# Finding 256 keys per query by counting scores bit by bit, in place of 32 rounds of MAX8

## The chip, the cores and the metric

The kernel runs on one core of a Trainium2 chip, as one launch. The metric is device time in microseconds of that core. VectorE, ScalarE, TensorE, GpSimd and the DMA queues each have an in-order instruction queue of their own, and the kernel ties them together with semaphores written by hand.

## The reference

Three blocks follow one another on x of 1024 positions by 1024 channels: the first mixes convolutions and neighbourhood attention, the second is the one that is changed here, the third mixes window attention, a gated linear attention and a state-space branch. In the second block three branches run on one projection: sparse attention A, gated units B, and difference attention C, each gated and summed, and an MLP follows. What the change touches is how A picks its keys: for each query a score over all keys, and the 256 best of those that are not in the future.

```python
def dsa_attention(q, k, v, q_idx, k_idx, w_idx):
    top_k = min(TOPK_MAX, n_keys // 4)          # 256
    def block(i):                               # 128 queries at a time
        ...
        dots = jnp.einsum('bqhd,bsd->bqhs', qib, k_idx).astype(jnp.float32) * idx_scale
        score = jnp.einsum('bqh,bqhs->bqs', wb.astype(jnp.float32) * w_scale, jax.nn.relu(dots))
        score = jnp.where(causal[None], score, -jnp.inf)
        _, sel = lax.top_k(score, top_k)
        ...
        logits = jnp.where(valid[:, :, None, :], logits, NEG)
        p = jax.nn.softmax(logits, axis=-1).astype(v.dtype)
        return jnp.einsum('bqhk,bqkhd->bqhd', p, vg)

def diff_attention(q, k, v, lam, lambda_init, subln_g):
        ...
        logits = jnp.einsum('bqhcd,bshcd->bhcqs', qb, k).astype(jnp.float32) * scale   # scale = 32 ** -0.5
        p = jax.nn.softmax(logits, axis=-1)
        a = p[:, :, 0] - lam * p[:, :, 1]
```

## The kernel before

The 1024 positions are 8 tiles of 128 queries. Tile i sees (i + 1) x 128 keys. Tiles 0 and 1 have at most 256 keys, so a search is needed for tiles 2 to 7 alone, with 384, 512, 640, 768, 896 and 1024 keys. No key is gathered: `s.notsel` holds a one for each key that was not picked, and L2209 adds it times -1e30 to the attention scores of that tile.

Block 2's mix (`mix2`, the functions ending in `_mix2`) starts with the projections that the search and the difference attention need. From about 1119 us three strands of work are woven together, and the same weave is written for each engine:

- the search: `pe_index2`, `act_index2`, `dve_index2` and `index` in `pool_mix2`. Per tile and per 512 keys TensorE makes four products, ScalarE takes their Relu (L2293), VectorE adds them up with weights (L2077, L2079). Then VectorE does 32 rounds of MAX8 (the eight largest of each row, L2092) and MATCH_REPLACE8 (these eight overwritten with -3e38, L2094); what differs from the scores afterwards has been picked (L2098).
- attention: `*_diff2`, the difference attention of 8 tiles with 4 heads each, and behind it `*_attend2`, the sparse attention. Per head: scores on TensorE, their maximum on VectorE (L2112 and its scaling L2114; L2212), Exp with a running sum on ScalarE (L2310, L2373), for the difference the combination of two softmaxes on VectorE (L2127, L2129, L2131), transposes on TensorE (L368), copies out of PSUM on ScalarE (L1831), products with the values. At each tile's end VectorE scales the output (L2147 to L2157 with a root on GpSimd, or L2237) ahead of another transpose.
- beside them: `*_filler2` (the gated units and the projections of queries, keys and values of A; L2190, L2194), then the 24 gate projections (`pe_gates`, `act_gates`). Each of these steps is some three or six matmuls; one gate is 16 steps, and its two halves are copied out by ScalarE at L765. The weights of these projections are split in two parts ahead of use, by ScalarE (L514) and GpSimd (L522).

Each strand is a generator that yields at the end of a step. `both(a, b, ratio)` runs `ratio` steps of b for each of a. The weave is `both(search, both(attention, beside, R2), R1)` with R1 = 2.3 and R2 = 2.0, so each search step is followed by 2.3 steps of the beside strand, and for each two of these there is one attention step. `rest(n)` holds n steps' place on an engine that has nothing to do in them; each engine has to count the same number of steps, since the PSUM banks are handed out in that order. A score unit of 512 keys is one step and each round of MAX8 and MATCH_REPLACE8 is one, 208 in all. The attention strand may not start a tile's sparse scores ahead of its search: `selected` yields until the flag `("index", i)` is set.

Three PSUM banks (`p.pg`) are handed around among index products, transposes and gates; TensorE waits for the copy that frees a bank before it fills it.

Of the kernel before, what the change touches and what calls it, by code (L numbers as in the profile page):

```python
# [16 lines left out]
NEG = -1.0e30  # L17
# [390 lines left out]
def rest(n):  # L408
    for _ in range(n):
        yield  # L410
# [1299 lines left out]
LAMBDA_INIT = 0.2  # L1710
OFF = [sum(range(1, i + 1)) * 128 for i in range(9)]

# [41 lines left out]
def mix2(p, s, c2):  # L1754
# [3 lines left out]
    s.kiT = p.sb(c2, [128, S])  # L1758
    s.notsel = p.sb(c2, [128, 36 * 128], BF16)
    s.rb = [p.sb(c2, [128, 512]) for _ in range(2)]  # L1760
    s.score, s.work = [p.sb(c2, [128, S]) for _ in range(2)]
    s.P1 = [p.sb(c2, [128, S]) for _ in range(2)]
# [6 lines left out]
    s.iw = sm[:, 0:32].rearrange("p (t h) -> p t h", h=4)  # L1769
    s.m8, s.rms4, s.mx, s.lam = sm[:, 32:40], sm[:, 40:44], sm[:, 44:52], sm[:, 64:66]  # L1770
    s.s1, s.s2, s.rat, s.amx, s.asum = [p.sb(c2, [128, 8]) for _ in range(5)]
# [5 lines left out]
    s.sqd = p.sb(c2, [128, 256])  # L1777
    s.kn = s.work[:, :].rearrange("p (t c) -> p t c", c=128)
    s.t_c = [p.expect(f"y{i}") for i in range(6)]
# [92 lines left out]

R1, R2 = 2.3, 2.0

# [12 lines left out]

def index_chunks():

    return [(i, k0, min(512, (i + 1) * 128 - k0)) for i in range(2, NT) for k0 in range(0, (i + 1) * 128, 512)]  # L1890


def pe_index2(p, s, T, flags):
    T.wait_ge(*s.U["iq", 1, 1].free)
    T.wait_ge(*s.U["kt", 1].free)
    for i, k0, m in index_chunks():
        for h in range(4):
# [6 lines left out]
        if k0 + m == (i + 1) * 128:  # L1904
            yield from rest(32)
            flags.add(("index", i))
            yield


# [109 lines left out]
def dve_mix2(p, s, V, Vd, Vf):  # L2019
# [27 lines left out]
    for t in range(NT):  # L2047
        v.tensor_scalar(s.kn[:, t, 0:64], s.kn[:, t, 0:64], s.kmv[:, t, 0:1], s.score[:, t:t + 1],
                        ALU.subtract, ALU.mult).then_inc(*V.step())
        V.own()  # L2050
        v.tensor_copy(s.kn[:, t, 64:128], s.kn[:, t, 0:64]).then_inc(*V.give(s.s_knormed))
    for name, dst in (("cq", s.cqT), ("ck", s.ckT)):
        for c in range(2):
            u = s.U[name, c, 0]
            V.wait_ge(*u.full)
            v.tensor_copy(half(dst, c, 0), u.x[:, :]).then_inc(*V.free(u))
    for t in range(0, NT, 2):
# [7 lines left out]


def dve_index2(p, s, V, flags):
    v = V.e
    V.wait_ge(*s.U["kt", 1].full)
    n = 0  # L2070
    for i, k0, m in index_chunks():
        for h in range(4):
            r, sc, wt = s.rb[n % 2][:, 0:m], s.score[:, k0:k0 + m], s.iw[:, i, h:h + 1]
# [9 lines left out]
        nk = (i + 1) * 128  # L2083
        if k0 + m < nk:
            continue
        dg = s.score[:, nk - 128:nk]
        V.own()
        v.tensor_tensor(dg, dg, p.tri[:, :], ALU.add).then_inc(*V.step())
        src = s.score
        for r in range(32):  # L2090
            V.own()
            v.max(s.m8, src[:, 0:nk]).then_inc(*V.step())  # L2092
            V.own()
            v.match_replace(s.work[:, 0:nk], s.m8, src[:, 0:nk], -3.0e38).then_inc(*V.step())  # L2094
            src = s.work
            yield
# [105 lines left out]
def dve_attend_scores(p, s, V, n):  # L2202
# [3 lines left out]
    if i < 2:  # L2206
        v.tensor_tensor(x[:, nk - 128:nk], x[:, nk - 128:nk], p.tri[:, :], ALU.add).then_inc(*V.step())
    else:
        v.scalar_tensor_tensor(x[:, 0:nk], s.notsel[:, OFF[i]:OFF[i] + nk], NEG, x[:, 0:nk],  # L2209
                               ALU.mult, ALU.add).then_inc(*V.step())  # L2210
# [35 lines left out]
def act_mix2(p, s, A, Ad, Af):  # L2246
# [17 lines left out]
    for name, dst in (("cq", s.cqT), ("ck", s.ckT)):  # L2264
        for c in range(2):
            closed(p, A, act_splits)
            u = s.U[name, c, 1]
            A.wait_ge(*u.full)
            a.activation(half(dst, c, 1), u.x[:, :], ACT.Copy).then_inc(*A.free(u))
            closed(p, A, act_splits)  # L2270
# [14 lines left out]
def act_index2(p, s, A, flags):  # L2285
    n = 0
    for i, k0, m in index_chunks():
        for h in range(4):
            u = s.U["index", i, k0, h]
# [4 lines left out]
            n += 1  # L2294
        yield
        if k0 + m == (i + 1) * 128:
            yield from rest(32)
            flags.add(("index", i))
            yield


def act_diff_scores(p, s, A, n):
    nk = (n // 4 + 1) * 128
    for c in range(2):
# [3 lines left out]
        if n >= 2:  # L2308
            A.wait_ge(*(s.K["diff_p", n - 2] if c else s.p1_done[n - 2]))
        A.e.activation((s.P2 if c else s.P1)[n % 2][:, 0:nk], u.x[:, 0:nk], ACT.Exp, bias=m, scale=32.0 ** -0.5,  # L2310
                       accum_out=(s.s2 if c else s.s1)[:, n % 8:n % 8 + 1]).then_inc(*A.free(u))
# [90 lines left out]
def pool_mix2(p, s, G, Gd, Gf):  # L2402
    G.all_of(s.begin)
    G.all_of(s.t_c)
    G.e.affine_select(out=s.wsT[:, :, :], in_=s.wsT[:, :, :], compare_op=ALU.is_ge, fill=0.0, base=0,
                      pattern=[[0, 4], [1, 128]], channel_multiplier=-1).then_inc(*G.give(s.s_ws))
    for half_of_ki in range(2):
        closed(p, G, pool_splits)
    G.wait_ge(*s.K["kmv"])
    pool_root(p, G, s.score[:, 0:8], s.kmv[:, :, 1], 1.0, 1e-6).then_inc(*G.give(s.s_kroot))  # L2410
    for half_chunk in range(14):
# [3 lines left out]
    def index():  # L2415
        for i, k0, m in index_chunks():
            yield
            if k0 + m == (i + 1) * 128:
                yield from rest(32)
                flags.add(("index", i))  # L2420
                yield

# [1773 lines left out]
```

## Time and profile before

| | us |
|---|---|
| median of 3 runs | 4049.48 |
| lowest and highest | 4046.31, 4059.98 |
| the profiled execution | 4041.11 |
| its span, first to last instruction | 4039.4 |

The page's first part gives each engine's busy time, its second part the span in 40 slices of 101 us. The changed work lies in slices 12 to 19:

```profile
PE   6998988878988888898899999999889998899999
PEld 3486555558876656566788889998877886697779
DVE  1003445844077878872433333334644435213422
ACT  3002223233142332223322121113333232141331
```

Each digit is the busy share of a slice in tenths. A busy TensorE is one whose pipeline has something in it, at whatever clock; the clock it was granted is a column of the table by stage. The waits view says for each idle time which instruction's semaphore came last.

### The profile page before, as it was taken

To read this page: it belongs to the slowest core of one execution; us is meant where nothing else is said; L and a number is where in the kernel's file an instruction comes from. 1 tells how busy PE (TensorE), PEld (TensorE's weight loads), DVE (VectorE), ACT (ScalarE), POOL (GpSimd) and SP (SyncE) were. 2 spreads that over 40 slices of the span, in tenths; PEclk is the share of its full clock that TensorE was granted. 3 is DMA by queue.
4 is the path that set the end of the run, shared out by engine and by line. 5 is a ranking of instruction groups with operands and counts; after the bars stand their busy time and mean duration, and the time that the engine had idled before them with its cause. 6 is when DMAs were issued, how large, how long until landed. Compare 5 with 4: busy or idle time off the path is not lost. (4 is left out here: it accounts for less than half of the span.)

```text
span 4039.4 us, 48769 instructions
## 1 busy us (share of the span) xinstructions
PE 3664.8 (91%) x20616; PEld 2955.0 (73%) x20616; DVE 1760.8 (44%) x3004; ACT 1070.1 (26%) x1983; POOL 644.9 (16%) x527
## 2 busy tenths in 40 slices
PE   6998988878988888898899999999889998899999
PEld 3486555558876656566788889998877886697779
DVE  1003445844077878872433333334644435213422
ACT  3002223233142332223322121113333232141331
POOL 0000000002121101102311111113321112221441
PEclk9999998988898989999999999999999999999999
DMA  6111000022110111112511111111111111111242
GB/s 225 31 32 62 11 21 1 1 94 67 37 32 22 35 40 52 45 44 89 182 53 53 42 53 42 43 53 53 50 39 53 43 47 43 41 50 53 92 147 96
DMA packets 224730, 229.08 MB, mean 57 GB/s; under 512 B 11633, under 2 KB 181761, under 8 KB 224385
## 3 DMA queue, kind: packets, MB, share of 16 engines
q1 hardware_dynamic: 210688, 200.79, 16.0%
q10 hardware_dynamic: 13824, 25.17, 1.6%
q8 instruction: 163, 2.67, 0.3%
q14 instruction: 55, 0.44, 0.0%
HBM read 188.18 MB, written 37.75 MB: 56 GB/s over the span
## 5 line engine op out<-in xcount | busy, mean ns | idle before, releaser
L356 PE MATMUL pg<-t,t 128*128 128x256 f32 (+3 forms) x8024 | 1531.6, 345 | 70.5 <-ACT t L765 19.1
L356 PEld LDWEIGHTS pg<-t,t 128*128 128x128 f32 (+1 forms) x8024 | 1237.2, 197 | 265.7 <-issue 77.6
L356 PE MATMUL pg<-t 128*128 128x256 f32 (+7 forms) x5642 | 1221.6, 371 | 82.9 <-POOL t L2711 18.9
L356 PEld LDWEIGHTS pg<-t 128*128 128x128 f32 (+3 forms) x5642 | 870.6, 194 | 295.4 <-issue 162.5
L522 POOL TENSOR_TENSOR t<-t,t 128x1024 fp32r<-128x1024 f32 (+2 forms) x129 | 303.6, 2362 | 1188.4 <-ACT t L514 1188.3
L356 PEld LDWEIGHTS po<-t 128*128 128x128 f32 (+3 forms) x2734 | 372.4, 192 | 70.0 <-issue 30.8
L356 PE MATMUL po<-t 128*128 128x64 f32 (+5 forms) x2734 | 401.1, 296 | 8.9 <-DVE t L1298 8.9
L368 PE MATMUL pg<-t 128*128 128x128 f32 x1196 | 197.4, 299 | 176.8 <-DVE t L2131 33.0
L368 PEld LDWEIGHTS pg<-t 128*128 128x128 f32 x1196 | 152.0, 153 | 264.4 <-issue 109.3
L356 PE MATMUL po<-t,t 128*128 128x512 f32 (+2 forms) x1448 | 293.0, 352 | 0.9 <-ACT t L765 0.9
L356 PEld LDWEIGHTS po<-t,t 128*128 128x128 f32 (+1 forms) x1448 | 229.1, 190 | 42.6 <-issue 7.6
L687 POOL TENSOR_SCALAR t<-t 128x1 f32<-128x1 f32 (+3 forms) x107 | 38.0, 355 | 1349.3 <-ACT t L656 877.2
L356 PE MATMUL pss<-t 64*128 64x256 f32 (+10 forms) x1248 | 219.0, 417 | 22.7 <-DMA t<-in_w_ada_dram 21.6
L356 PEld LDWEIGHTS pss<-t 64*128 64x128 f32 (+4 forms) x1248 | 107.9, 173 | 130.0 <-issue 111.6
L2711 POOL TENSOR_TENSOR t<-t 128x512 fp32r<-128x512 f32 x64 | 82.8, 1293 | 620.6 <-ACT t L2693 620.6
L2092 DVE MAX8 t<-t 128x8 f32<-128x384 f32 (+5 forms) x192 | 170.7, 889 | 3.1
L2094 DVE MATCH_REPLACE8 t<-t 128x384 f32<-128x384 f32 (+5 forms) x192 | 168.2, 876 | 0.0
L514 ACT ACTIVATE t<-t 128x1024 fp32r<-128x1024 f32 (+2 forms) x129 | 132.4, 1041 | 112.4 <-DMA t<-in_w_out_dram 42.7
L2661 DVE TENSOR_TENSOR t<-t,pg 128x256 f32<-128x256 f32 x192 | 80.2, 420 | 149.4 <-PE pg L356 149.4
L2649 DVE TENSOR_TENSOR t<-t 128x512 f32<-128x512 f32 x64 | 44.3, 692 | 229.5 <-ACT t L2689 229.5
L2679 ACT ACTIVATE t<-t 128x1024 fp32r<-128x1024 f32 x64 | 66.3, 1051 | 218.8 <-PE po L356 218.1
L2639 DVE TENSOR_TENSOR t<-t 128x1024 fp32r<-128x1024 f32 x64 | 85.7, 1343 | 54.0 <-ACT t L2679 54.0
(364 smaller groups left out, 2521.7 us busy)
## 6 DMA issues: line engine op xcount, KB each, us to landing
t<-in_w_in_dram SPq DMA_DIRECT2D x100, 512.0 KB, 4.0
t<-in_w_ff_dram SPq DMA_DIRECT2D x32, 1024.0 KB, 5.4
gates_between<-t ACTq DMA_DIRECT2D x96, 256.0 KB, 2.0
t<-gates_between SPq DMA_DIRECT2D x96, 256.0 KB, 2.7
t<-in_w_in_dram SPq DMA_DIRECT2D x15, 1024.0 KB, 5.3
t<-in_w_ada_dram SPq DMA_DIRECT2D x12, 1024.0 KB, 5.5
t<-in_x_dram SPq DMA_DIRECT2D x16, 512.0 KB, 9.4
t<-in_w_out_dram SPq DMA_DIRECT2D x8, 1024.0 KB, 9.0
```

The lines of the kernel that those rows point to most:

```text
L356: ins = T.e.matmul(out, a, b, start=start and i == 0, stop=stop and i == n - 1, skip_group_check=True)
L368: ins = T.e.transpose(u.x[:, n * 128:n * 128 + 128], b, p.ident[:, :])
L514: A.e.activation(p.high[:, i, 0:n], p.raw[:, i, 0:n], ACT.Copy).then_inc(*A.give(p.s_whigh))
L522: G.e.tensor_tensor(p.low[:, i, 0:n], p.raw[:, i, 0:n], p.high[:, i, 0:n].bitcast(F32), ALU.subtract).then_inc(*G.give(p.s_wlow))
L687: G.e.tensor_scalar(out, sums, 1.0 / n, eps, ALU.mult, ALU.add).then_inc(*G.step())
L2092: v.max(s.m8, src[:, 0:nk]).then_inc(*V.step())
L2094: v.match_replace(s.work[:, 0:nk], s.m8, src[:, 0:nk], -3.0e38).then_inc(*V.step())
L2639: v.tensor_tensor(lo, w.w[:, :, (i % 2) * n:(i % 2) * n + n], hi.bitcast(F32), ALU.subtract).then_inc(*V.give(s.s_split))
L2649: v.tensor_tensor(b, b, b, ALU.mult).then_inc(*V.step())
L2661: v.tensor_tensor(xs, xs, u.x[:, 0:256], ALU.add).then_inc(*V.free(u))
L2679: a.activation(mlp_part(s, i)[0], w.w[:, :, (i % 2) * n:(i % 2) * n + n], ACT.Copy).then_inc(*A.give(s.s_high))
L2711: G.e.tensor_tensor(half(s.al, c, h), s.tmp[n % 2], half(s.ah, c, h).bitcast(F32), ALU.subtract).then_inc(*G.give(s.s_act))
```

## The change

The search for the 256th largest score of each query is made by bisecting over the bits of a float. Where at least 256 scores are not negative the threshold is sought among positive numbers; otherwise scores and the threshold are taken with the other sign and the count is adjusted (`sign`, `least`). A positive float's bits order like its value, so 31 bits are tried from the highest down: the trial value is the threshold so far with one more bit set (an OR on int32), the scores at or above it are counted for all keys of a row with one TENSOR_SCALAR that has a sum output, and the bit is kept where the count suffices (a compare and a predicated copy).

Tiles 2, 3 and 4 make batch 0, tiles 5, 6 and 7 batch 1. In batch 0 VectorE counts all three tiles of a bit. In batch 1 VectorE counts tile 5, and ScalarE sums Sign(trial - score) for tiles 7 and 6; VectorE waits for both sums ahead of the compare. After the last bit, tiles 6 and 7 get one more count on VectorE, which tells ties from larger scores. Then `dve_picked` marks for each tile what is below the threshold, and of the scores equal to it those beyond the 256th in order of position (a running sum by TENSOR_TENSOR_SCAN).

Besides: each score unit of one head is now a step, so the search has 40 + 2 x 104 = 248 steps, and R1 is 1.75. Each tile has a score buffer of its own, and `notsel` of a tile lies in the score buffer of the tile before. GpSimd writes the constants with 43 memsets of one column each at the start of the mix. The factor 32 ** -0.5 of the difference attention moves from the maximum (L2114) and the Exp to the copies of the queries out of PSUM.

```diff
-R1, R2 = 2.3, 2.0
+R1, R2 = 1.75, 2.0
...
+def picking(batch, flags):
+
+    yield from rest(2 + 31 * len(batch))
+    for i in batch:
+        yield from rest(2)
+        flags.add(("index", i))
+        yield
...
-        src = s.score
-        for r in range(32):
-            V.own()
-            v.max(s.m8, src[:, 0:nk]).then_inc(*V.step())
-            V.own()
-            v.match_replace(s.work[:, 0:nk], s.m8, src[:, 0:nk], -3.0e38).then_inc(*V.step())
-            src = s.work
-            yield
...
-        v.tensor_tensor(s.notsel[:, OFF[i]:OFF[i] + nk], s.score[:, 0:nk], s.work[:, 0:nk],
-                        ALU.is_equal).then_inc(*V.step())
...
+def dve_count(s, V, x, i, than, op):
...
+    V.e.tensor_scalar(q.unread[x][k % 2][:, 0:(i + 1) * 128], s.sc[i][:, :], than, 0.0, op, ALU.add,
+                      accum_out=q.count[:, i - 2:i - 1]).then_inc(*V.step())
...
+    if x == 0:
+        for b in range(30, -1, -1):
+            V.own()
+            for i in batch:
+                dve_count(s, V, x, i, q.trial[:, i - 2:i - 1], ALU.is_ge)
+                if i < batch[-1]:
+                    yield
+            V.own()
+            v.tensor_tensor(q.taken[:, g], q.count[:, g], q.least[:, g], ALU.is_ge).then_inc(*V.step())
+            dve_taken(q, V, g, b)
+            yield
+    else:
+        for b in range(30, -1, -1):
+            V.own()
+            dve_count(s, V, x, 5, q.trial[:, 3:4], ALU.is_lt)
+            yield
+            yield
+            V.own()
+            V.wait_ge(*q.s_signs.at(2 * (31 - b)))
+            v.tensor_tensor(q.taken[:, g], q.count[:, g], q.most, ALU.is_le).then_inc(*V.step())
+            dve_taken(q, V, g, b)
+            yield
...
+def dve_taken(q, V, g, b):
+
+    V.own()
+    V.e.copy_predicated(q.P[:, g], q.taken[:, g], q.trial[:, g]).then_inc(*V.step())
+    V.own()
+    if b:
+        dve_trial(q, V, g, b - 1)
...
+def act_signs(s, A, flags):
...
+    for b in range(31):
+        A.wait_ge(*q.s_trial.at(31 + b + 1))
+        for i in (7, 6):
...
+            A.e.activation(q.unread_signs[n % 2][:, 0:(i + 1) * 128], s.sc[i][:, :], ACT.Sign,
+                           bias=q.trial[:, i - 2:i - 1], scale=-1.0, accum_out=q.count[:, i - 2:i - 1]
+                           ).then_inc(*A.give(q.s_signs))
+            n += 1
+            yield
+        yield
...
+def dve_picked(s, V, x, flags):
...
+        v.tensor_scalar(sc, sc, q.sign[:, c:c + 1], None, ALU.mult).then_inc(*V.step())
+        V.own()
+        dve_count(s, V, x, i, T, ALU.is_gt)
+        counted = V.prev
+        v.tensor_scalar(tie, sc, T, None, ALU.is_equal).then_inc(*V.step())
...
+        v.tensor_tensor_scan(rank, tie, tie, 0.0, ALU.add, ALU.max).then_inc(*V.step())
+        yield
+        V.own()
+        v.scalar_tensor_tensor(tie, rank, need, tie, ALU.is_gt, ALU.mult).then_inc(*V.step())
+        V.own()
+        v.scalar_tensor_tensor(s.notsel[i][:, :], sc, T, tie, ALU.is_lt, ALU.add).then_inc(*V.step())
         flags.add(("index", i))
...
-        V.own()
-        v.tensor_scalar(m, m, 32.0 ** -0.5, None, ALU.mult).then_inc(*V.step())
```

## Rows read from the trace of the kernel before

**Rows 1.** The page: span, and busy time of each engine

```profile
span 4039.4 us, 48769 instructions
...
PE 3664.8 (91%) x20616; PEld 2955.0 (73%) x20616; DVE 1760.8 (44%) x3004; ACT 1070.1 (26%) x1983; POOL 644.9 (16%) x527
```

**Rows 2.** By stage: length; busy PE, PEld, DVE, ACT, POOL; clock; DMA; GB/s

```profile
1119.00:1307.00 188.00, 155.28 (x901) 127.42 (x900) 148.82 (x393) 73.81 (x148) 38.04 (x40) 0.89 0.10 26
1307.00:1556.00 249.00, 210.15 (x1070) 156.43 (x1068) 208.31 (x388) 78.64 (x150) 26.76 (x19) 0.92 0.13 38
1556.00:1791.00 235.00, 207.40 (x908) 146.75 (x907) 211.72 (x297) 68.28 (x143) 26.70 (x12) 0.95 0.17 50
1791.00:1883.00 92.00, 88.53 (x441) 67.62 (x441) 15.30 (x16) 26.14 (x43) 11.96 (x5) 1.00 0.17 55
```

**Rows 3.** TensorE's waits, 1119 to 1883: us in total, times, longest

```profile
PE pg L368 <- DVE t L2131: 33.0, 19, 3.3
PE pg L356 <- ACT t L765: 19.4, 16, 4.2
PE pg L368 <- DVE t L2237: 15.3, 5, 6.1
PE pg L368 <- DVE t L2157: 14.6, 6, 4.4
```

**Rows 4.** Groups by line, VectorE, 1119 to 1883: count, busy, mean ns, idle before

```profile
L2092 DVE MAX8 t<-t 128x8 f32<-128x384 f32 (+5 forms) x192 | 170.7, 889 | 3.1
...
L2094 DVE MATCH_REPLACE8 t<-t 128x384 f32<-128x384 f32 (+5 forms) x192 | 168.2, 876 | 0.0
...
L2094 DVE MATCH_VALUE_LOAD t<-t 128x8 f32 x192 | 17.7, 92 | 6.6
...
L2114 DVE TENSOR_SCALAR t<-t 128x1 f32<-128x1 f32 x64 | 9.8, 153 | 2.2
...
L2127 DVE RECIPROCAL t<-t 128x1 f32<-128x1 f32 x32 | 4.9, 154 | 0.0
```

**Rows 5.** The same by form, 1119 to 1900

```profile
L2112 DVE TENSOR_REDUCE t<-pss 128x1 f32<-128x1024 f32 x8 | 9.8, 1225 | 0.3
...
L2112 DVE TENSOR_REDUCE t<-pss 128x1 f32<-128x384 f32 x8 | 4.5, 558 | 0.3
...
L2131 DVE SCALAR_TENSOR_TENSOR t<-t 128x640 f32<-128x640 f32 x4 | 3.5, 885 | 0.1
...
L2077 DVE TENSOR_SCALAR t<-t 128x384 f32<-128x384 f32 x2 | 0.8, 420 | 5.1 <-ACT t L2293 5.1
...
L2077 DVE TENSOR_SCALAR t<-t 128x128 f32<-128x128 f32 x1 | 0.3, 285 | 2.9 <-ACT t L2293 2.9
```

**Rows 6.** The same by form, whole run

```profile
L3910 DVE TENSOR_TENSOR_SCAN t<-t 128x1024 f32<-128x1024 f32 x2 | 4.5, 2280 | 0.0
...
L3199 DVE TENSOR_SCALAR t<-t 128x4 f32<-128x4 f32 x16 | 2.6, 162 | 0.0
```

**Rows 7.** Groups by form, GpSimd, 1119 to 1883

```profile
L522 POOL TENSOR_TENSOR t<-t,t 128x1024 fp32r<-128x1024 f32 x35 | 83.4, 2388 | 527.4 <-ACT t L514 527.4
```

**Rows 8.** Line L2180: shortest, median and longest duration in ns, first and last start

```profile
L2180 DVE TENSOR_SCALAR t<-t x8: 380/406/2470, 1164.2 to 1199.1; 128x256 f32<-128x256 f32 x8
```

**Rows 9.** Groups by form, ScalarE, 1119 to 1900

```profile
L2310 ACT ACTIVATION_READ_ACCUMULATOR t<-pss,t 128x1 f32 x64 | 12.3, 193 | 0.0
...
L2310 ACT ACT_TABLE_LOAD x8 | 10.3, 1283 | 0.1
...
L2310 ACT ACTIVATE t<-pss,t 128x1024 f32<-128x1024 f32 x8 | 8.9, 1116 | 21.2 <-DVE t L2114 21.2
```

**Rows 10.** Groups by form, GpSimd, whole run

```profile
L4186 POOL MEMSET const-float32-0.0<- 128x1 f32 x1 | 0.1, 99 | 0.3 <-issue 0.3
```

**Rows 11.** Timelines of GpSimd and TensorE around 1000 us: start, length

```profile
1001.59 2.35 POOL L522 TENSOR_TENSOR t<-t,t 128x1024 fp32r<-128x1024 f32 x1 [2.92 <-ACT t L514]
...
990.70 65.60 PE L356 MATMUL pg<-t,t 128*128 128x68 f32 x288 [5.14 <-POOL t L522]
```

More of the change, by code:

```diff
@@ L1710 @@
 LAMBDA_INIT = 0.2
-OFF = [sum(range(1, i + 1)) * 128 for i in range(9)]
+TOP = 256
+BATCHES = ((2, 3, 4), (5, 6, 7))
 def host_tb(rpb):
@@ L1758, in mix2 @@
     s.kiT = p.sb(c2, [128, S])
-    s.notsel = p.sb(c2, [128, 36 * 128], BF16)
     s.rb = [p.sb(c2, [128, 512]) for _ in range(2)]
-    s.score, s.work = [p.sb(c2, [128, S]) for _ in range(2)]
+    select_buffers(p, s, c2)
     s.P1 = [p.sb(c2, [128, S]) for _ in range(2)]
@@ L1777, in mix2 @@
     s.sqd = p.sb(c2, [128, 256])
-    s.kn = s.work[:, :].rearrange("p (t c) -> p t c", c=128)
+    s.kn = s.P1[0][:, :].rearrange("p (t c) -> p t c", c=128)
     s.t_c = [p.expect(f"y{i}") for i in range(6)]
@@ L1885, in selected, with index_units @@
         yield from until(flags, ("index", n // 4))
-def index_chunks():
-    return [(i, k0, min(512, (i + 1) * 128 - k0)) for i in range(2, NT) for k0 in range(0, (i + 1) * 128, 512)]
+def picking(batch, flags):
[4 more added lines that the diff above has]
+        yield
+def index_units(batch):
+    return [(i, k0, min(512, (i + 1) * 128 - k0), h) for i in batch for k0 in range(0, (i + 1) * 128, 512)
+            for h in range(4)]
 def pe_index2(p, s, T, flags):
@@ L1895, in pe_index2 @@
     T.wait_ge(*s.U["kt", 1].free)
-    for i, k0, m in index_chunks():
-        for h in range(4):
+    for batch in BATCHES:
+        for i, k0, m, h in index_units(batch):
             hp = 64 * (h % 2)
@@ L1902, in pe_index2 @@
                ).then_inc(*T.fill(u))
-        yield
-        if k0 + m == (i + 1) * 128:
-            yield from rest(32)
-            flags.add(("index", i))
             yield
+        yield from picking(batch, flags)
 def pe_diff_scores(p, s, T, n):
@@ L2055, in dve_mix2 @@
             V.wait_ge(*u.full)
-            v.tensor_copy(half(dst, c, 0), u.x[:, :]).then_inc(*V.free(u))
+            if name == "cq":
+                v.tensor_scalar(half(dst, c, 0), u.x[:, :], 32.0 ** -0.5, None, ALU.mult).then_inc(*V.free(u))
+            else:
+                v.tensor_copy(half(dst, c, 0), u.x[:, :]).then_inc(*V.free(u))
     for t in range(0, NT, 2):
@@ L2070, in dve_index2 @@
     n = 0
-    for i, k0, m in index_chunks():
-        for h in range(4):
-            r, sc, wt = s.rb[n % 2][:, 0:m], s.score[:, k0:k0 + m], s.iw[:, i, h:h + 1]
+    for x, batch in enumerate(BATCHES):
+        for i, k0, m, h in index_units(batch):
+            sc, r, wt = s.sc[i][:, k0:k0 + m], s.rb[n % 2][:, 0:m], s.iw[:, i, h:h + 1]
             V.wait_ge(*s.U["index", i, k0, h].free)
@@ new lines, in dve_taken @@
+def dve_taken(q, V, g, b):
+    V.own()
+    V.e.copy_predicated(q.P[:, g], q.taken[:, g], q.trial[:, g]).then_inc(*V.step())
+    V.own()
+    if b:
+        dve_trial(q, V, g, b - 1)
+def act_signs(s, A, flags):
+    q, n = s.q, 0
+    yield from rest(2)
+    for b in range(31):
+        A.wait_ge(*q.s_trial.at(31 + b + 1))
+        for i in (7, 6):
+            if n >= 2:
+                A.wait_ge(*q.s_signs.at(n - 1))
+            A.e.activation(q.unread_signs[n % 2][:, 0:(i + 1) * 128], s.sc[i][:, :], ACT.Sign,
+                           bias=q.trial[:, i - 2:i - 1], scale=-1.0, accum_out=q.count[:, i - 2:i - 1]
+                           ).then_inc(*A.give(q.s_signs))
+            n += 1
+            yield
+        yield
+    for i in BATCHES[1]:
+        yield from rest(2)
+        flags.add(("index", i))
+        yield
@@ L2268, in act_mix2 @@
             A.wait_ge(*u.full)
-            a.activation(half(dst, c, 1), u.x[:, :], ACT.Copy).then_inc(*A.free(u))
+            a.activation(half(dst, c, 1), u.x[:, :], ACT.Copy, scale=32.0 ** -0.5 if name == "cq" else 1.0
+                         ).then_inc(*A.free(u))
             closed(p, A, act_splits)
@@ L2286, in act_index2 @@
     n = 0
-    for i, k0, m in index_chunks():
-        for h in range(4):
+    for batch in BATCHES:
+        for i, k0, m, h in index_units(batch):
             u = s.U["index", i, k0, h]
@@ L2294, in act_index2 @@
             n += 1
[L2295 to L2298, printed above, removed]
             yield
+        yield from (act_signs(s, A, flags) if batch is BATCHES[1] else picking(batch, flags))
 def act_diff_scores(p, s, A, n):
@@ L2409, in pool_mix2 @@
     G.wait_ge(*s.K["kmv"])
-    pool_root(p, G, s.score[:, 0:8], s.kmv[:, :, 1], 1.0, 1e-6).then_inc(*G.give(s.s_kroot))
+    pool_root(p, G, s.kroot, s.kmv[:, :, 1], 1.0, 1e-6).then_inc(*G.give(s.s_kroot))
     for half_chunk in range(14):
@@ L2415, in index @@
     def index():
[L2416 to L2421, printed above, removed]
+        for batch in BATCHES:
+            yield from rest(len(index_units(batch)))
+            yield from picking(batch, flags)
     def attend():
```

95 lines of the change are left out of this document (85 added, 10 removed).

## The prediction

> **What bounds the kernel now.** I read the first part of the page first: TensorE is busy 91% of the span, VectorE 44%, ScalarE 26% [rows 1]. A kernel of that shape gains from lighter VectorE work only where TensorE stands still, so the next view is the table by stage. The change acts in block 2's mix, from 1119 us (first index product) to 1883 us (last gate product). I cut it where the work changes: 1307 (gated units and their projections done), 1556 (difference attention over), 1791 (last pass of the top-256 search), 1883. TensorE idles 32.7, 38.9, 27.6 and 3.5 us in the four stretches, and its granted clock is 0.89, 0.92, 0.95 and 1.00 [rows 2]. The clock has two levels, 1.2 and 2.4 GHz, so a mean of 0.89 means 22% of the time at the low one, and what is lost is (1 - clock) x length: 20.7 + 19.9 + 11.8 = 52 us. So the mix holds 99 us of idle TensorE ahead of 1791 and 52 us of slow clock. In the same stretches VectorE is busy 79%, 84% and 90%; in the fourth, where the search is over, 17%, and there TensorE is busy 96% at full clock [rows 2]. That is the picture of a stage in which VectorE's queue holds TensorE up.
>
> Who ends TensorE's waits says it by name: VectorE's L2131 33.0 us, L2237 15.3, L2157 14.6, then ScalarE's L765 19.4 [rows 3]. The three VectorE lines make 62.9 us. Is VectorE late because its own inputs are, or because its queue is full? The reciprocal that opens each difference (L2127) never found VectorE idle before it, 0.0 us in 32 times [rows 4]: its inputs were always there and the queue was full. L765 is the copy that empties a gate's PSUM bank; it stands behind Exps in ScalarE's queue, and part of its 19.4 us is a chain of latencies that lighter VectorE work does not shorten.
>
> **What is removed.** 192 rounds of MAX8 (170.7 us), MATCH_REPLACE8 (168.2) and the value load (17.7), and 64 one-column scalings at L2114 (9.8): 366.4 us of VectorE [rows 4]. The scaling's two replacements ride on copies that are there anyway, at no cost.
>
> **What is added on VectorE.** Which speed a TENSOR_SCALAR with a sum has, no row shows. Low bound: the plain TENSOR_SCALAR at L2077, 285 ns at 128 and 420 at 384, so 218 ns + 0.53 ns per element. High bound: TENSOR_REDUCE, 558 ns at 384 and 1225 at 1024, so 158 ns + 1.04 per element [rows 5]. Batch 0 counts 384 + 512 + 640 = 1536 elements in three instructions per bit: 1.46 or 2.07 us. Batch 1 counts 768 in one: 0.62 or 0.96 us. Times 31 bits: 65 or 94 us. I take 94, since an operation that sums is nearest to the row that reduces. After each bit come three operations on three columns (compare, predicated copy, OR with the next bit); the 128x4 TENSOR_SCALAR costs 162 ns [rows 6], so 62 x 3 x 0.162 = 30 us. The picking per tile is a flip, a count, a tie mark, a scan and two three-operand passes, one of which takes the place of L2098. Over the six tiles' 4608 elements: two plain passes 7.5 us, a count 5.7, the scan at 2280 ns per 1024 10.3 [rows 6], the extra pass at 885 ns per 640 6.4 [rows 5], about 30. The opening counts and flips and the two closing counts of batch 1 are 15 us by the same prices. Sum 169 us (140 with the fast counts); net 366 - 169 = 197 us less on VectorE, out of 584 [rows 2].
>
> **What GpSimd does to that.** GpSimd's weight split (L522) takes 2388 ns and runs 35 times in the mix, 83.4 of 764 us [rows 7], and a plain 256-wide TENSOR_SCALAR that normally takes 380 to 406 ns took 2470 once [rows 8]. I read that as one instruction that waited for a split to end. Some 170 full-width added passes x 11% x half of 2.4 us = 22 us come back, so VectorE ends near 409 us, 57% of a stage of some 710 us. The Trainium skill's GPSIMD Engine Reference (Key points) says that GpSimd shares its SBUF interfaces with VectorE and that instructions in a two-port mode or with two SBUF inputs contend; MAX8 is neither and a count may be. The row at 2470 ns agrees. By that rule alone the new work is more exposed than the old, and it is a rival below.
>
> **What is added on ScalarE.** In batch 1 each bit takes a Sign over 1024 and one over 896 with a read of the sum. The nearest rows are Exp at 1024 from PSUM, 1116 ns, and the read, 193 ns [rows 9]; 896 scaled from that is about 1.01 us. That is 2.51 us a bit, 78 us in all, on an engine that is busy 247 of 764 us [rows 2]. How dense is that? The order of work is counted in steps of the gates' and projections' strand: 168 steps to the last projection and 24 x 16 for the gates, 552 in all, so 764/552 = 1.38 us each, and 1.24 us in the last stretch (74 steps in 92 us). A bit takes 3 index steps x 1.75 = 5.25 of them, 6.5 us at the better pace. ScalarE's other work is 247/552 x 5.25 = 2.3 us, so 4.9 of 6.5 us, 75%. VectorE has 1.0 + 0.5 for its count and small steps. Both fit. New is the wait at the third index step, where VectorE stops until both sums are there; behind it in VectorE's queue stand the maxima of the attention scores, for which ScalarE's Exp waits, and behind the Exps the copies that free TensorE's banks (L765). It has 1.75 steps of slack, 2.2 us, after the second Sign was due. I charge 8 us of TensorE's time to it, between nothing and 78 (all of the Signs exposed), nearest to nothing because of the 75%. The three picks at the end of batch 1 put about 20 us of VectorE work into 9 index steps, 16 strand steps, 20 us: a short crowd like those of now; 5 us, between 0 and 20.
>
> **What moves.** The ratio goes from 2.3 to 1.75 strand steps per index step while the index steps go from 208 to 248, so the search ends at strand step 434 in place of 478. Tile 5 is first asked for at step 432 and is ready at 423; tile 2 at 348, ready at 200. The order adds no wait. Some 43 memsets of one column go ahead of the second weight split in GpSimd's queue: at 99 ns each [rows 10], and up to as much between them, 4 to 9 us. That split starts at 1001.59 us, and TensorE works on without a break from 990.70 for 65.6 us on earlier chunks [rows 11], so they are covered; without that cover they would cost up to 9 us. The new buffers cost no time.
>
> **Sum.** The VectorE-led waits (62.9 us) fall to a quarter: the load between a score's maximum and its combination halves or better, and L2131's wait is 33.0/32 = 1.0 us per head on average. That is -47. Of the clock loss I take half, -26, since the first stretch's loss also comes from short round trips for which TensorE waits whatever the search does. Then +8 and +5. Together -60 us. The profiled execution took 4041.1 us (span 4039.4 [rows 1] and 1.7 around it), which gives 3981; the median of the three runs shown is 8.4 us above it, so I forecast a median of 3989. The best end: all four stretches like the last, 99 us of idle down to 21 and no clock loss, -130, so 3919. The forecast's own range is 3930 to 4037.
>
> **Rivals.** A: the waits are latency, not load. TensorE's stops stay as they are because each is a round trip (product, maximum, Exp, combination, transpose), and only VectorE's idle time grows. For it: L765's 19.4 us; against it: L2127's zero idle. It gives 4037 to 4060, with 4049 less a microsecond or two for L2114 in the middle, 4047. B, slower: ScalarE's Signs hold up the emptying of PSUM banks in batch 1. It decides once ScalarE's load per bit passes TensorE's pace, 6.5 us against my 4.9. If each bit shows TensorE its two Signs, 31 x 2.51 = +78, less 40 gained elsewhere: 4087. C: Sign is not in Exp's table. A table load costs 1283 ns [rows 9], 62 of them 80 us, ScalarE at 7.5 us a bit against 6.5; 31 x 1.0 = +31 on top of B's crowding of some 40, less 40: 4080. Copy and Relu stand between the Exps without loads, which speaks against it. The Trainium skill (ScalarE: Activation LUTs, Table sets: the hidden batching unit) says that cheap functions are in every set, which would make it nothing. D: the contention with GpSimd is the rule rather than one in nine. If every one of the 124 counts lasts as long as a split, 2.4 us, they cost 298 us in place of 94, VectorE's relief is gone and the time is 4049, no change; against it stand the 11% of the time in which a split runs. That rule of the Trainium skill (GPSIMD Engine Reference, Key points) is behind it. The case would also be how the change fails to do what it says, namely lighten VectorE.
>
> **Chances.** Forecast 0.79, A 0.08, B 0.06, C 0.03, D 0.04. What a measurement of this kernel tells from no change is about 0.3%, 12 us: faster 0.80 (the forecast and a little of A), within 0.10, slower 0.10. The range of 3935 to 4050 leaves out B, C and the ends of the others, and takes in A, D and the fast counts.
>
> **What the profile after would show.** Right: the mix some 60 us shorter; VectorE near 410 us in it; waits on L2131, L2237 and L2157 under 20 us; clock above 0.94 in each stretch; counts near the reduce's price; no table load at the Signs; each search step's wait for the Signs short. Wrong: long idle VectorE ahead of the compare in batch 1 with TensorE waiting for L765 (B), loads beside Signs (C), counts at 2 us and more (D), or TensorE's idle unchanged with VectorE half empty (A).

## The result, and the profile after

| | before | after |
|---|---|---|
| median, us | 4049.48 | 4039.55 |
| lowest and highest | 4046.31 to 4059.98 | 4034.96 to 4045.85 |
| profiled span | 4039.4 [rows 1] | 4037.8 |
| ratio to before, 95% interval | | 0.9973 [0.9961, 0.9985] |

The kernel became faster by 0.27%, some 11 us. I had forecast 3989, so most of 60 us did not come. The page's first part, of after:

```profile
PE 3683.7 (91%) x20616; PEld 2961.4 (73%) x20616; DVE 1587.3 (39%) x2880; ACT 1136.2 (28%) x2107; POOL 645.7 (16%) x570
```

VectorE lost 173.5 us of work against [rows 1] and ScalarE gained 66. The load moved as planned; the time did not follow. Where it stayed is read in the table by stretch (start:end, length, busy us and count of PE, PEld, DVE, ACT, POOL, granted clock, DMA share, GB/s), of after, to be laid beside [rows 2]:

```profile
1119.00:1307.00 188.00, 156.74 (x830) 124.86 (x828) 124.49 (x354) 70.29 (x143) 35.14 (x38) 0.85 0.09 24
1307.00:1556.00 249.00, 220.12 (x1061) 152.72 (x1062) 160.18 (x369) 97.27 (x185) 26.62 (x17) 0.94 0.13 38
1556.00:1791.00 235.00, 215.69 (x1013) 159.29 (x1012) 112.06 (x233) 122.46 (x241) 29.75 (x14) 0.98 0.19 54
```

TensorE idles 31.3, 28.9 and 19.3 us, together 79.5 where it was 99.2. The clock loss, (1 - clock) x length, is 28.2 + 14.9 + 4.7 = 47.8 us where it was 52.4. So 24 us came back of the 60, and in the first stretch the clock is even lower than before, 0.85 against 0.89. TensorE's waits of after, 1119 to 1883 (who waited, for whom: us in total, times, longest), to be laid beside [rows 3]; L2296, L2322 and L2402 are L2131, L2157 and L2237 of before:

```profile
PE pg L356 <- ACT t L765: 24.0, 17, 6.7
PE pg L368 <- DVE t L2296: 21.4, 15, 5.3
PE pg L368 <- DVE t L2322: 10.7, 5, 5.9
...
PE pg L368 <- DVE t L2402: 4.3, 2, 3.7
```

The three VectorE lines fell from 62.9 to 36.4 us. That is a gain of 26.5 against the 47 that I had written down. Of the gain in idle and clock, some 16 us then went somewhere that neither number shows. The groups by form show it: the four widths of the search's index products on TensorE, first before, then after (busy us, mean ns | idle before them):

```profile
L356 PE MATMUL pg<-t 64*128 64x512 f32 x48 | 19.7, 748 | 5.8 <-ACT t L765 3.2 <-ACT t L2293 2.6
...
L356 PE MATMUL pg<-t 64*128 64x384 f32 x16 | 4.6, 528 | 0.6 <-ACT t L2293 0.6
...
L356 PE MATMUL pg<-t 64*128 64x256 f32 x8 | 1.7, 428 | 0.5 <-ACT t L2293 0.5
L356 PE MATMUL pg<-t 64*128 64x128 f32 x8 | 1.3, 353 | 0.4 <-ACT t L2293 0.4
```

```profile
L356 PE MATMUL pg<-t 64*128 64x512 f32 x48 | 30.3, 713 | 1.5 <-ACT t L2507 1.5
...
L356 PE MATMUL pg<-t 64*128 64x384 f32 x16 | 7.3, 535 | 2.9 <-ACT t L765 2.9
...
L356 PE MATMUL pg<-t 64*128 64x256 f32 x8 | 3.3, 499 | 0.7 <-ACT t L765 0.7
...
L356 PE MATMUL pg<-t 64*128 64x128 f32 x8 | 2.1, 341 | 2.1 <-ACT t L2507 2.1
```

The same 40 products (two records each) take 27.3 us before and 43.0 after. The mean ns of one hardly differs (713 against 748), the busy time does: before, they overlap one another. The reason is in the order. Heads 0 and 2 lie in rows 0 to 63 and heads 1 and 3 in rows 64 to 127 (`hp = 64 * (h % 2)`). Before, a step issued all four heads' products; after, it issues one, and another strand's matmuls come between. Two stretches of TensorE's timeline (start, length), before and then after, say what that costs:

```profile
1572.58 1.13 PE L356 MATMUL pg<-t 64*128 64x512 f32 x4
```

```profile
1408.11 1.12 PE L356 MATMUL pg<-t 64*128 64x512 f32 x2
```

Two products of different row halves, issued one behind the other, take 1.13 us; one alone takes 1.12 us. In these stretches the second is free because it stands next to the first.

VectorE shows the other side of the one-head step. Its waits of after:

```profile
DVE t L2127 <- ACT t L2459: 58.5, 28, 4.0
...
DVE t L2193 <- ACT t L2228: 42.0, 20, 4.0
...
DVE t L2125 <- ACT t L2459: 20.7, 7, 6.7
```

It stands 79.2 us for the Relus of single heads (L2459). Before, with four Relus in a step, it stood 34.2. Whatever is queued behind (the maxima and combinations of the attention heads) stands with it. The 42.0 us for the Signs (L2228) looks worse than it is, as e4 shows below.

### The profile page after: what moved, and what is told of

Same layout as the page of the kernel before. It is cut to its first block and busy times, and to the rows that moved or that the text cites. A ratio compares the mean times of both kernels' runs of the same rounds, so it can differ in the third digit from the quotient of the medians.

```text
span 4037.8 us, 48876 instructions
## 1 busy us (share of the span) xinstructions
PE 3683.7 (91%) x20616; PEld 2961.4 (73%) x20616; DVE 1587.3 (39%) x2880; ACT 1136.2 (28%) x2107; POOL 645.7 (16%) x570
## 5 line engine op out<-in xcount | busy, mean ns | idle before, releaser
L356 PE MATMUL pg<-t 128*128 128x256 f32 (+6 forms) x5642 | 1239.8, 371 | 83.0 <-POOL t L2872 18.8
L522 POOL TENSOR_TENSOR t<-t,t 128x1024 fp32r<-128x1024 f32 (+2 forms) x129 | 303.7, 2363 | 1162.2 <-ACT t L514 1162.2
L356 PEld LDWEIGHTS po<-t 128*128 128x128 f32 (+3 forms) x2734 | 370.4, 192 | 69.6 <-issue 30.2
L368 PE MATMUL pg<-t 128*128 128x128 f32 x1196 | 197.8, 300 | 152.6 <-DVE t L2296 21.4
L356 PE MATMUL pss<-t 64*128 64x256 f32 (+10 forms) x1248 | 217.1, 414 | 22.6 <-DMA t<-in_w_ada_dram 21.4
L2145 DVE TENSOR_SCALAR_CACHE_REDUCE t<-t 128x384 bf16<-128x384 f32 (+1 forms) x138 | 111.2, 824 | 1.7
L1333 ACT ACTIVATE t<-pss,t 128x768 f32<-128x768 f32 (+1 forms) x64 | 59.3, 927 | 145.0 <-DVE t L1283 144.9
```

The lines of the kernel that those rows point to most:

```text
L356: ins = T.e.matmul(out, a, b, start=start and i == 0, stop=stop and i == n - 1, skip_group_check=True)
L368: ins = T.e.transpose(u.x[:, n * 128:n * 128 + 128], b, p.ident[:, :])
L522: G.e.tensor_tensor(p.low[:, i, 0:n], p.raw[:, i, 0:n], p.high[:, i, 0:n].bitcast(F32), ALU.subtract).then_inc(*G.give(p.s_wlow))
L1333: A.e.activation(s.pb[n % 2][:, 0:nw + 256], u.x[:, 0:nw + 256], ACT.Exp, bias=s.mx[:, n % 16:n % 16 + 1], accum_out=s.sums[:, n % 16:n % ...
L2145: V.e.tensor_scalar(q.unread[x][k % 2][:, 0:(i + 1) * 128], s.sc[i][:, :], than, 0.0, op, ALU.add, accum_out=q.count[:, i - 2:i - 1]).then ...
```

## The experiments

Theories: M, the one-head step gives back what the lighter search gains (row halves no longer run side by side, VectorE waits head by head). A, the waits are latency, so lighter VectorE work is worth little. B, the Signs take the gain. Each ratio is to executions of before that were measured beside the run (their medians are 4045 to 4050 us), so a difference between two kernels in us is the difference of their ratios times 4049.5. Lines of e1, e5, e6 and e10 stand one or two below those of after (L2126 is L2125, L2128 is L2127; L2298 is L2296, L2324 is L2322, L2461 is L2459).

**e1_pairs and e2_apart: the step, in both directions.** e1 is after with two products, Relus and sums per step; e2 is before with one. The number of steps changes with it, and so does R1, which keeps the search's end at the same strand step.

```diff
 # e1_pairs, in pe_index2, dve_index2 and act_index2 of after
-R1, R2 = 1.75, 2.0
+R1, R2 = 1.9, 2.0
...
-            yield
+            if h % 2:
+                yield
```

```diff
 # e2_apart, in the same three functions of before
-R1, R2 = 2.3, 2.0
+R1, R2 = 2.0, 2.0
...
-        yield
+            yield
```

> The changed kernel with two index products per search step (heads 0 and 1, then 2 and 3) in place of one: 228 search steps, ratio 1.9 so that the search ends at the same strand step, 433. Theory P (pairing): the two products of a pair read different halves of the 128 rows and ran side by side before the change; one per step takes that away, and in the traces the 40 index products cost TensorE 43.0 us after against 27.3 before. P expects TensorE's busy time on the index products back at 27 to 29 us and the run 12 to 20 us faster than the changed kernel, 4020 to 4028. Theory L (what is left of the waits is latency, and the spacing costs nothing of its own) expects the changed kernel's time within 5 us, 4035 to 4045.

> The kernel before with one index product per search step and the ratio at 2.0 (238 steps, end at 476 in place of 478); MAX8 and MATCH_REPLACE8 stay. P expects the index products at 41 to 44 us of TensorE and the run 12 to 20 us slower than before, 4061 to 4069. L expects before's time within 5 us.

e1: 4008.68 us, 0.9909 [0.9895, 0.9923]. e2: 4095.65 us, 1.0125 [1.011, 1.0141]. So e1 is 26 us faster than after and e2 51 us slower than before, where 12 to 20 us had been expected of either. The one-head step, with the ratio of 2.0 that comes with it, costs the kernel before 51 us, its MAX8 search untouched. Its index products take 30.2 + 7.3 + 2.8 + 1.9 = 42.2 us, as in after. The waits of e2, first TensorE's, then VectorE's:

```profile
PE pg L368 <- DVE t L2131: 51.6, 24, 5.1
...
PE pg L368 <- DVE t L2237: 20.3, 5, 7.2
PE pg L368 <- DVE t L2157: 17.5, 5, 5.4
```

```profile
DVE t L2079 <- ACT t L2293: 56.8, 28, 3.8
...
DVE t L2077 <- ACT t L2293: 22.2, 10, 5.2
```

VectorE's wait for Relus is 79.0 us here too, 34.2 in before. The VectorE-led waits of TensorE rise from 62.9 to 89.4. M's direction stands in both. Its size holds two things: fewer strand steps are left for the rounds or bits when the products take more, so the lower R1 also crowds them (see e10).

**e6_same_half: which part of the step it is.** e1 with the heads ordered 0, 2, 1, 3, so that a step's two products lie in the same half. Steps, ratio and every other instruction are those of e1.

```diff
-            for h in range(4)]
+            for h in (0, 2, 1, 3)]
...
-            if h % 2:
+            if h in (2, 3):
                 yield
```

> As e1_pairs, but the two products of a step are heads 0 and 2, then 1 and 3, which read the same half of the rows; still adjacent, still two per step, ratio 1.9. If the gain of e1_pairs is that the two halves work side by side (P), TensorE's index products cost 40 us or more again and the run is 12 us or more slower than e1_pairs, 4021 to 4035. If it is that two products follow one another without other work between them, or that the steps are fewer, it stays within 5 us of e1_pairs.

4031.28 us, 0.9952 [0.9935, 0.997]: 0.43% or 17 us slower than e1. TensorE's timeline, e1 and then e6:

```profile
1404.65 1.13 PE L356 MATMUL pg<-t 64*128 64x512 f32 x4
```

```profile
1435.94 1.98 PE L356 MATMUL pg<-t 64*128 64x512 f32 x4 [0.69 <-ACT t L765]
```

Two products of one half take 1.98 us, two of different halves 1.13. All 40 take 41.2 us in e6 and 23.6 in e1. These 17.6 us are as large as the whole difference in time, but they are not all that changed: in e6 13.7 us more go to the slow clock, TensorE idles 5.8 us less (the account below), and VectorE waits 53.1 us for Relus in place of 31.6. What is shown is that the order of the heads alone is worth 17 us. The Trainium skill (TensorEngine Tiling (Array Packing), Tiling Modes: Key Properties) says that different tiles of the array can execute weight loads and matmuls in parallel; with two tiles of 64 rows that is what 1.13 against 1.98 us shows. The rest of the way from after to e6 (0.9973 to 0.9952) has overlapping intervals and isn't shown by itself.

**e5_fours: the change with before's step.** e1 with all four heads in a step.

```diff
-R1, R2 = 1.9, 2.0
+R1, R2 = 2.0, 2.0
...
-            if h % 2:
+            if h == 3:
                 yield
```

> The changed kernel with all four index products of a unit in one step, as before the change (218 steps, ratio 2.0, end at strand step 436). Pairs already ran side by side in e1_pairs (4009); four need four of the three banks, so the fourth waits for a Relu. Expected: index products at 27 us of TensorE as in the kernel before, 4 us over e1_pairs' 23.6, and the run within 8 us of e1_pairs on the slow side, 4009 to 4017.

4000.26 us, 0.9872 [0.9853, 0.989], that is 52 us less than before and 41 less than after. It is faster than both kernels, and faster than the 4009 to 4017 that were expected. The stretches of e5:

```profile
1119.00:1307.00 188.00, 161.81 (x938) 133.01 (x937) 142.21 (x413) 77.56 (x158) 37.59 (x40) 0.89 0.11 28
1307.00:1556.00 249.00, 221.70 (x1151) 162.12 (x1151) 159.13 (x377) 121.47 (x235) 29.88 (x20) 0.97 0.15 44
1556.00:1791.00 235.00, 220.50 (x1046) 162.14 (x1046) 97.48 (x177) 104.48 (x202) 28.61 (x12) 0.99 0.19 54
```

Idle 68.0 us, clock loss 20.7 + 7.5 + 2.4 = 30.5. Its waits, TensorE's and VectorE's:

```profile
PE pg L368 <- DVE t L2298: 14.5, 10, 4.2
PE pg L368 <- DVE t L2324: 9.7, 6, 4.5
```

```profile
DVE t L2126 <- ACT t L2461: 15.8, 8, 3.8
...
DVE t L2128 <- ACT t L2461: 2.2, 5, 0.5
```

VectorE waits 18.0 us for Relus in place of 79.2, and TensorE waits 24.2 for the two VectorE lines in place of 32.1. From e1 to e5 the products' time doesn't change (23.6 and 24.2 us); the 15 us between them go with VectorE's waits for Relus (31.6 to 18.0 us) and the clock (40.4 to 30.5 us lost). R1 goes from 1.9 to 2.0 as well. Which of these leads, the runs don't tell.

**e3_one_round and e8_one_bit: what the search's load is worth.** e3 is before with 1 of 32 rounds per tile, e8 is e1 with 1 of 31 bits; the steps are kept by yields and rests. Both leave out the selection of keys, so the attention runs over other keys than the reference's; its amount of work is the same. e3 is built on before with its four products per step, whatever its expectation says of steps apart.

```diff
 # e3_one_round, dve_index2 of before
         for r in range(32):
+            if r:
+                yield
+                continue
```

```diff
 # e8_one_bit, batch 0 and batch 1 of e1 (act_signs alike)
         for b in range(30, -1, -1):
+            if b < 30:
+                yield from rest(3)
+                continue
```

> The previous kernel with one round of MAX8 and MATCH_REPLACE8 per tile in place of 32, the steps of the other 31 left empty, index products one per step: it picks 8 keys per query in place of 256, so the selection is left out. It takes some 345 us of VectorE's work away and adds nothing on ScalarE. If VectorE's load is what holds TensorE up (my prediction's step), it is 60 us or more faster than e2_apart, about 4000 or less. If what remains is round trips and clock, it is less than 30 us faster than e2_apart, and near the changed kernel's 4040.

> e1_pairs with one bit tried in place of 31 (steps kept empty), so the threshold is not found and the selection is left out. Takes some 125 us of VectorE and 76 us of ScalarE away. If VectorE's load still costs TensorE what it did in e3_one_round (0.23 us per us), it is 29 us faster than e1_pairs or more, 3980 or less. If only round trips are left, within 12 us of e1_pairs, 3997 to 4009.

e3: 3965.73 us, 0.9803 [0.9789, 0.9817]. e8: 3975.77 us, 0.9822 [0.9802, 0.9841]. The stretches of e3:

```profile
1119.00:1307.00 188.00, 169.48 (x1027) 140.17 (x1025) 88.19 (x247) 80.59 (x164) 40.71 (x43) 0.91 0.11 29
1307.00:1556.00 249.00, 233.19 (x1143) 172.91 (x1143) 100.97 (x213) 88.16 (x177) 30.97 (x19) 0.93 0.17 48
1556.00:1791.00 235.00, 226.60 (x1095) 166.57 (x1094) 56.92 (x76) 74.92 (x140) 28.56 (x12) 1.00 0.18 54
```

VectorE's load in them falls from 568.9 to 246.1 us and the time by 80: 0.25 us per us. A fails as the main account, since nothing but load was taken away. e5 takes away 568.9 - 398.8 = 170 us for 52, 0.30 per us; my forecast was 60 for 197, also 0.30. e8 says that the counts and Signs still cost e1 35 us, 0.9909 to 0.9822.

**e4_dve_counts and e9_fours_dve: without Signs.** After, and e5, with all three counts of batch 1 on VectorE.

```diff
-    if x == 0:
+    if True:
...
-        yield from (act_signs(s, A, flags) if batch is BATCHES[1] else picking(batch, flags))
+        yield from picking(batch, flags)
```

> The changed kernel with all counts of batch 1 on VectorE and no Sign on ScalarE: VectorE gets 31 x (1.13 + 1.26 + 0.17) = 79 us more, ScalarE 79 us less, and VectorE's wait for the sums (42.0 us in the changed kernel's trace) is gone. If the Signs delay the copies that free TensorE's banks (rival B), it is 5 to 20 us faster than the changed kernel. If VectorE's load is what counts, it is 8 to 20 us slower. Within 5 us: neither matters at this density.

> e5_fours with all counts of batch 1 on VectorE and no Sign on ScalarE: ScalarE 79 us less, VectorE 79 us more. With products apart (e4_dve_counts) this changed nothing: 0.9974 of before against 0.9973. If the density of VectorE's work in that part is still under what TensorE notices, it is within 5 us of e5_fours again (0.986 to 0.989 of before). If the Signs were worth having once TensorE runs faster, it is 6 to 18 us slower, at 0.23 us per us of load.

e4: 4035.68 us, 0.9974 [0.9963, 0.9984], where after has 0.9973. e9: 3994.24 us, 0.9869 [0.9853, 0.9885], where e5 has 0.9872. In both orders the Signs cost or bring nothing that the intervals show. B fails as an account of the time: VectorE's 42.0 us in front of the compare was time that nobody else wanted. Its mechanism is there in small, as TensorE's wait for L765 falls from 24.0 to 16.6 us without the Signs (e4) and from 21.4 to 15.9 (e9), and the time does not follow. And the split between the engines, the most elaborate part of the change, earns nothing: in e9 the third stretch has VectorE at 131.20 us in place of 97.48, TensorE's busy time in it is 225.14 in place of 220.50. e9 is the simpler of the two best versions.

**e7_fold: the scaling alone.** Before, with 32 ** -0.5 folded into the copies of `cq` and the 64 scalings gone.

```diff
-            v.tensor_copy(half(dst, c, 0), u.x[:, :]).then_inc(*V.free(u))
+            if name == "cq":
+                v.tensor_scalar(half(dst, c, 0), u.x[:, :], 32.0 ** -0.5, None, ALU.mult).then_inc(*V.free(u))
+            else:
+                v.tensor_copy(half(dst, c, 0), u.x[:, :]).then_inc(*V.free(u))
...
-        V.own()
-        v.tensor_scalar(m, m, 32.0 ** -0.5, None, ALU.mult).then_inc(*V.step())
```

> The kernel before with only the fold of 32 ** -0.5 into the copies of the queries (the 64 scalings of one column, 9.8 us of VectorE, gone). Each stands between a maximum and the Exp that waits for it. By load alone, at the 79 us that e3_one_round gave for 345 us of VectorE, it is worth 2 us. If it shortens the round trip, up to 64 x 0.15 = 10 us. Expected 2 to 6 us faster than before.

4042.5 us, 0.9982 [0.997, 0.9993]: 7 us for 9.8 us of VectorE work, 0.74 per us, where the search's load is worth 0.25. The interval reaches from 3 to 12 us, 0.3 to 1.2 per us, so that it weighs more is only just clear of the noise, and how much more is open. The scaling stood between a maximum and the Exp that waited for it.

**e10_fours_dense: how tightly the search is woven in.** e5 with R1 = 1.6: 218 steps end at strand step 349 in place of 436, mostly beside the difference attention.

```diff
-R1, R2 = 2.0, 2.0
+R1, R2 = 1.6, 2.0
```

> e5_fours with the ratio at 1.6 in place of 2.0: the same 218 search steps in 349 strand steps in place of 436, so a quarter more of VectorE's search work per strand step, next to the difference attention. If VectorE's density there is what ends in TensorE's waits, 8 to 20 us slower than e5_fours, with longer waits on the combination of the difference. If it is a matter of totals alone, within 5 us.

4025.42 us, 0.9946 [0.9933, 0.9959]: 30 us slower than e5 with the same instructions. TensorE's wait for the combinations (L2298) is back, 26.3 us in 17 times where it was 14.5 in e5. The load matters where it is crowded. 8 to 20 us had been expected.

This bears on after too. Its 208 steps of bits and picks lie in 208 x 1.75 = 364 strand steps, e5's in 416 and e10's in 333. By e10's 30 us for 83 strand steps fewer, after's 52 fewer would be 19 us of the 41 between after and e5 (an estimate on a straight line). Crowding is not all of it: e10 is crowded more than after and is still 11 us faster, with intervals that don't overlap, and e6 against e1, at one ratio, has 17 us for the row halves. How the rest divides between crowding and VectorE's waits for Relus is open; e2's 51 us hold the same mixture.

**All runs in one account.** For each kernel, from its own table of the three stretches (672 us) and its own groups: idle TensorE, clock loss, index products, each as a difference to before (99.2, 52.4 and 27.3 us), and their sum beside the ratio times 4049.5.

| | idle | clock | products | sum | measured |
|---|---|---|---|---|---|
| after | -19.7 | -4.6 | +15.7 | -9 | -11 |
| e1_pairs | -22.2 | -12.0 | -3.7 | -38 | -37 |
| e2_apart | +16.0 | +14.1 | +14.9 | +45 | +51 |
| e3_one_round | -56.5 | -18.1 | +1.1 | -74 | -80 |
| e4_dve_counts | -24.5 | -6.9 | +15.8 | -16 | -11 |
| e5_fours | -31.2 | -21.9 | -3.1 | -56 | -52 |
| e6_same_half | -28.0 | +1.7 | +13.9 | -12 | -19 |
| e7_fold | -4.7 | -9.9 | -1.8 | -16 | -7 |
| e8_one_bit | -46.2 | -26.2 | -3.7 | -76 | -72 |
| e9_fours_dve | -34.0 | -21.9 | -3.1 | -59 | -53 |
| e10_fours_dense | -16.5 | -4.4 | -1.6 | -23 | -22 |

The clock is printed to two digits, which is 3.4 us over 672, and the sums are of one execution each, the ratios of four and more. The three terms come within 9 us of every kernel. For after and e7 that is nearly as much as what is to be explained or more, so the account orders the large differences and does not prove the small ones; a slow clock in idle time is also in two of its columns.

## Why the prediction was wrong

**The step that failed** is "What moves": "The order adds no wait." I counted the strand steps of the new order and asked when each tile would be ready. I did not ask what the four index products had been to one another while they stood in one step, and charged nothing to TensorE for taking them apart, nor for the smaller share of strand steps left to the bits. In after TensorE is busy 16 us longer with the products, VectorE waits 45 us more for Relus (79.2 against 34.2), and most of the clock gain is missing. With four heads in a step and the ratio of 2.0 that goes with it (e5), the change brings 52 of the 60 us that I forecast. Of the 41 us between after and e5, 17 are shown to be the row halves (e6 against e1); the remaining 24 are crowding and waits for Relus together, not separated. The trace of before had it: 48 records of 748 ns are 35.9 us of matmuls in 19.7 us of busy time, so they overlap. I never looked at that group, because the diff changed only a `yield` around it.

**What is removed and added on VectorE: right in its sum, partly by luck.** 409 us forecast for the mix, 410.43 measured (1119 to 1883). By form, of after (line, engine, operation, shapes and count | busy us, mean ns | idle before):

```profile
L2145 DVE TENSOR_SCALAR_CACHE_REDUCE t<-t 128x768 bf16<-128x768 f32 x33 | 33.3, 1008 | 0.8
...
L2145 DVE TENSOR_SCALAR_CACHE_REDUCE t<-t 128x384 bf16<-128x384 f32 x33 | 20.1, 608 | 0.7
...
L2213 DVE COPY_PREDICATED t<-t 128x3 f32<-128x3 int32 x62 | 12.5, 201 | 2.3 <-DVE t L2193 0.2
L2182 DVE TENSOR_TENSOR t<-t 128x3 int32<-128x3 f32 x31 | 12.1, 392 | 1.1
L2145 DVE DVE_READ_ACCUMULATOR t<-t 128x1 f32 x138 | 11.5, 83 | 0.0
L2193 DVE TENSOR_TENSOR t<-t 128x3 int32<-128x3 f32 x31 | 11.3, 364 | 42.0 <-ACT t L2228 42.0
L2241 DVE TENSOR_TENSOR t<-t 128x3 int32<-128x3 int32 x62 | 10.1, 163 | 2.0
```

A count is 608 ns at 384 and 1008 at 768, 1.04 ns per element: the slope of the reduce, the high bound that I took. With a read of 83 ns behind each, the 31 bits take 31 x (0.608 + 0.739 + 0.872 + 1.008 + 4 x 0.083) = 110 us, not 94 (the 512 and 640 wide ones from the same view). The small steps' four rows sum to 46 us, not 30, but not because I had their price wrong: the median of each is 163 to 167 ns, near the 162 that I took, which is 31 us. The other 15 us are GpSimd's (next point). The 16 us too few for the counts stand against 5 us of contention too many (22 against 17) and against smaller rows that got lighter, the most at L2131 (L2296 in after), 29.8 us in place of 33.6.

**GpSimd's contention (22 us, and rival D): about right in size, wrong in where it acts.** I had it fall on full-width passes, and in D on every count. The lines of the counts and of batch 0's compare (shortest, median and longest ns; batch 1's, L2193, has 151, 164 and 1360):

```profile
L2145 DVE TENSOR_SCALAR_CACHE_REDUCE t<-t x138: 553/869/1279, 1177.5 to 1722.9; 128x384 bf16<-128x384 f32 x33, 128x512 bf16<-128x512 f32 x33, 128x640 bf16<-128x640 f32 x33, 128x768 bf16<-128x768 f32 x33
```

```profile
L2182 DVE TENSOR_TENSOR t<-t x31: 161/163/2283, 1189.5 to 1385.6; 128x3 int32<-128x3 f32 x31
```

A stretch of the timeline shows a count running beside a split (L522) and the compare behind it held until the split ends, at 1269.65:

```profile
1267.18 0.87 DVE L2145 TENSOR_SCALAR_CACHE_REDUCE t<-t 128x640 bf16<-128x640 f32 x1
1267.25 2.40 POOL L522 TENSOR_TENSOR t<-t,t 128x1024 fp32r<-128x1024 f32 x1 [23.05 <-ACT t L514]
...
1268.10 1.57 DVE L2182 TENSOR_TENSOR t<-t 128x3 int32<-128x3 f32 x1
```

Eight of the 138 counts ran beside a split and none lasted longer for it, so D is out. Eleven of the 62 compares took 0.9 to 2.3 us, and each ended within 0.1 us of the end of a split; one predicated copy took 2.31 us in the same way. Against the medians this is 15 us. Of the six flips (L2255) one plain TENSOR_SCALAR was held to 2322 ns, as in [rows 8]; another of its width took 0.62 us:

```profile
L2255 DVE TENSOR_SCALAR t<-t x6: 416/616/2322, 1388.7 to 1724.1; 128x384 f32<-128x384 f32 x1, 128x512 f32<-128x512 f32 x1, 128x640 f32<-128x640 f32 x1, 128x768 f32<-128x768 f32 x1
```

Together some 17 us. The rule of the Trainium skill that stood behind it (GPSIMD Engine Reference, Key points) says that instructions in a two-port mode or with two SBUF inputs contend. The compares have two SBUF inputs and agree. The counts agree if they, at twice the plain one's slope, run in neither form; no run here shows their mode.

**ScalarE: right in load, wrong in what hangs on it.**

```profile
L2228 ACT ACTIVATE t<-t 128x1024 bf16<-128x1024 f32 x31 | 35.5, 1144 | 15.6 <-DVE t L2241 15.1 <-ACT t L765 0.5
L2228 ACT ACTIVATE t<-t 128x896 bf16<-128x896 f32 x31 | 31.9, 1030 | 0.0
...
L2228 ACT ACTIVATION_READ_ACCUMULATOR t<-t 128x1 f32 x62 | 11.7, 189 | 0.0
L2507 ACT ACT_TABLE_LOAD x8 | 10.3, 1283 | 0.1
```

Together 79 us, forecast 78. No table load stands at L2228; the loads are the same 16 as before at the Exps, so C is out. B is out by e4 and e9, and of the 8 us for the Signs' wait nothing shows in the time.

**The waits and the clock: right in kind, right in size only with the step put back.** VectorE-led waits were to fall to a quarter, 16 us; they fell to 36.4 in after. In e5 the idle of TensorE fell by 31.2, against 47 - 8 - 5 = 34, and the clock loss by 21.9, against 26. In after they fell by 19.7 and 4.6. L765 did not fall (24.0 against 19.4), as I had said. A, latency in place of load, is out as the main cause by e3, e8 and e10, though e7 shows that a short instruction inside the round trip weighs more than the same time of the search's bulk.

**The memsets: right.** They took 94 ns each on GpSimd and end no wait of TensorE.

**Range and chances.** 4039.55 lies in the range of 3935 to 4050, at its end, but outside the forecast's own 3930 to 4037, and I had put that end down to A and D. None of my rivals held the mechanism that decided. It would have been found by asking of each strand what a finer step separates.

## What to carry to other kernels

Before a step of a hand-written order is made finer, look at what stands next to what inside it. Products over 64 rows that use different halves of the array ran at twice the pace only side by side, and a consumer that takes four results at once is held up once, not four times. Compare busy us with count x mean ns of a group, since instructions that overlap show there and in no wait. And price an engine's load by where it lies: the same VectorE work was worth 30 us more or less by its density, and one short instruction between a maximum and its Exp counted 0.7 us per us (0.3 to 1.2) where the search's bulk counted 0.25. When steps are regrouped, look at what the new ratio does to the density of everything else.

## What the runs showed of the hardware that I had not expected

- Two fp32 products over 64 rows, 512 wide: 1.13 us for two of different row halves, 1.98 for two of the same half, 1.12 for one alone (in stretches with a mean granted clock of 0.93 to 0.97).
- A TENSOR_SCALAR that also sums costs 1.04 ns per element and a read of 83 ns, twice the plain one's slope [rows 5]. Eight of its 138 instances ran beside one of GpSimd's splits, and none was stretched.
- A compare of two operands of three columns takes 163 ns and was held up to 2283 ns by a split of 2.4 us; a short instruction can carry the contention that the wide one beside it doesn't.
